# Three orders changed in a fused attention and recurrence stage: combine before maximum, turn before score, products between levels

**Profile.** One profiled execution on the slowest core, in us unless ns is written; L12 is line 12 of the kernel. 1 busy time (PEld: TensorE's weight loads), 2 busy tenths in 40 slices (PEclk: granted clock), 3 DMA queues, 4 the chain that ended last, 5 costly groups with the idle time before them and its releaser, 6 DMA issues. The chain is left out here.

```text
span 2696.0 us, 39209 instructions
## 1 busy us (share of the span) xinstructions
PE 2568.1 (95%) x15720; PEld 2146.5 (80%) x15720; DVE 1558.5 (58%) x1927; ACT 1143.7 (42%) x1917; POOL 901.5 (33%) x601
## 2 busy tenths in 40 slices
PE   7999999998897989897998999999999999999999
PEld 6888888887686868685887888887888887888887
DVE  5434343333676767776566666667666666356653
ACT  4434334332567777775564222324222223322221
POOL 4001100001515151503546545554555442236300
PEclk9999999999899999998999999999999999999999
DMA  4755555383544444217784433335333335777764
GB/s 159 264 181 192 188 203 202 126 264 122 126 102 115 106 115 106 76 40 238 231 288 156 117 87 106 107 112 195 106 102 112 91 106 173 265 259 278 241 202 130
DMA packets 343893, 430.79 MB, mean 160 GB/s; under 512 B 19232, under 2 KB 212768, under 8 KB 341024
## 3 DMA queue, kind: packets, MB, share of 16 engines
q1 hardware_dynamic: 343712, 428.29, 50.5%
HBM read 301.87 MB, written 129.50 MB: 160 GB/s over the span
## 5 line engine op out<-in xcount | busy, mean ns | idle before, releaser
L621 DVE TENSOR_TENSOR proj_w_lo<-proj_w_raw,proj_w_hi 128x2048 fp32r<-128x2048 f32 x56 | 128.9, 2302 | 230.4 <-ACT proj_w_hi L521 230.4
L768 PE MATMUL proj_prod<-proj_w_hi,proj_h_lo 128*128 128x512 f32 x640 | 250.0, 391 | 0.0
L1857 ACT ACTIVATE feed_a_hi<-lend_shared 128x1024 fp32r<-128x1024 f32 (+1 forms) x78 | 93.8, 1202 | 290.3 <-PE feed_v_bank L2161 142.0
L1164 ACT ACTIVATE att_expo<-att_ring,att_neg_max 128x1024 f32<-128x1024 f32 (+4 forms) x192 | 164.8, 862 | 73.6 <-DVE att_neg_max L1283 56.2
L2159 PE MATMUL feed_y_bank<-feed_b_hi,feed_a_hi 128*128 128x512 f32 x416 | 166.3, 400 | 16.8 <-DVE feed_results L2014 10.7
L1857 ACT ACTIVATE feed_a_hi<-ahead_full 128x1024 fp32r<-128x1024 f32 (+1 forms) x78 | 93.5, 1202 | 185.6 <-PE feed_y_bank L2161 137.3
L2161 PE MATMUL feed_y_bank<-feed_b_hi,feed_a_lo 128*128 128x512 f32 x416 | 164.8, 396 | 0.0
L2159 PE MATMUL feed_v_bank<-feed_b_hi,feed_a_hi 128*128 128x512 f32 x416 | 162.9, 392 | 1.1 <-DVE feed_results L2032 1.0
L1978 DVE TENSOR_TENSOR feed_a_lo<-lend_shared,feed_a_hi 128x1024 fp32r<-128x1024 f32 (+1 forms) x78 | 147.6, 1893 | 25.2 <-ACT feed_a_hi L1857 25.2
L2161 PE MATMUL feed_v_bank<-feed_b_hi,feed_a_lo 128*128 128x512 f32 x416 | 162.0, 389 | 0.0
L2160 PE MATMUL feed_v_bank<-feed_b_lo,feed_a_hi 128*128 128x512 f32 x416 | 161.8, 389 | 0.0
(11 more groups left out here) (337 smaller groups left out, 7313.3 us busy)
## 6 DMA issues: line engine op xcount, KB each, us to landing
proj_w_raw<-in_w_in_dram SPq DMA_DIRECT2D x56, 1024.0 KB, 6.5
lend_shared<-in_w_gate_dram SPq DMA_DIRECT2D x88, 256.0 KB, 4.0
ahead_full<-in_w_up_dram SPq DMA_DIRECT2D x88, 256.0 KB, 4.0
ff<-ahead_results SPq DMA_DIRECT2D x88, 256.0 KB, 2.6
ff<-ahead_ff_sum SPq DMA_DIRECT2D x66, 256.0 KB, 3.2
operands<-ahead_results SPq DMA_DIRECT2D x48, 256.0 KB, 3.1
lend_lent<-ff SPq DMA_DIRECT2D x28, 384.0 KB, 3.3
down_f_raw<-ff SPq DMA_DIRECT2D x28, 384.0 KB, 3.2
```

Source lines behind the costliest of these rows:

```text
L621: nc.vector.tensor_tensor(w_lo[n % 2][:], w_raw[n % 2][:], w_hi[n % 2][:].bitcast(F32), ALU.subtract).then_inc(w_lo_made, 1)
L768: last = pe.matmul(prod[t][:], lo[:, s, tile], wh[:, k, :], start=False, stop=stop)
L1164: nc.scalar.activation(expo[b][:, m, key:key + width], ring[:, bank * 512:bank * 512 + width], ACT.Exp, bias=neg_max[:, b, m:m + 1], accum ...
L1857: nc.scalar.activation(a_hi[:, first:end], full[g % 2][:, first:end], ACT.Copy).then_inc(a_hi_made, 1)
```

**Starting point.**

| | before |
|---|---|
| time, median of 3 runs | 2700.38 us |
| the profiled execution's own time | 2697.77 us |
| its span | 2696.0 us |
| TensorE matmul busy | 2568.1 us (95%) |
| VectorE busy | 1558.5 us (58%) |
| ScalarE busy | 1143.7 us (42%) |
| GpSimd busy | 901.5 us (33%) |

**Task.**

```python
def diff_attention(q, k, v, lam):
    mask = key_chunk[None, :] <= q_chunk[:, None]
    s = jnp.einsum('bhqd,bhkd->bhqk', q_blk, k)
    p = jax.nn.softmax(jnp.where(mask, s, -jnp.inf), axis=-1)   # two maps a head
    w = p[:, :, 0] - lam * p[:, :, 1]
    return jnp.einsum('bhqk,bhkv->bhqv', w, v)

def hgrn2_chunked(q, k, v, lf):
    ...
    scores = jnp.einsum('bhtk,bhsk,bhtsk->bhts', q_c, k_c, decay)
    o = einsum(scores, v_c) + einsum(q_c * jnp.exp(b_c), state)
    state = jnp.exp(b_last) * state + einsum(k_c * jnp.exp(b_last - b_c), v_c)
```

**Change tried.** On VectorE, `combine(s - 1)` is issued ahead of `maximum(s, 0)`. On TensorE, `turn(s - 1, g)` of the first two groups is issued ahead of `score(s, 1)`. On GpSimd, for the first head, the product of each level is issued in the level's iteration, where all were issued ahead of the first multiplication; the multiplication then waits for the product that it reads. ScalarE's order stays as it was.

```diff
                 if h == 0:
                     pool.wait_ge(rf_in, 16)
-                    for m in range(LEVELS):
-                        product(h, m)
                 for side in range(2):
                     pool.wait_ge(fill_done, filled(h, fill_at("diagonal", side, HALF - 1)))
...
                 for m in range(LEVELS):
+
+                    if h == 0:
+                        product(h, m)
                     for side in range(2):
...
                         if m:
+                            pool.wait_ge(whole_made, h * LEVELS + m)
                             pool.wait_ge(k_ready[side], h * LEVELS + m)
...
+                if 1 <= s <= TOTAL:
+                    combine(s - 1)
                 if live:
                     maximum(s, 0)
-                if 1 <= s <= TOTAL:
-                    combine(s - 1)
                 if fills:
                     read_fill(h, 2 * j)
...
                     fill(h, 2 * j)
+                for g in groups[:2]:
+                    turn(s - 1, g)
                 if live:
                     score(s, 1)
-                for g in groups[:2]:
-                    turn(s - 1, g)
                 if fills:
                     fill(h, 2 * j + 1)
```

**Outcome.** Change in run time: +0.88%.

| | before | after |
|---|---|---|
| time, median | 2700.32 us | 2721.86 us |
| span of the profiled execution | 2696.0 us | 2719.9 us |
| VectorE busy | 1558.5 us | 1572.2 us |
| TensorE busy | 2568.1 us | 2580.8 us |

The ratio is 1.0088, with a 95% interval of 1.0073 to 1.0103: by it the change costs about 24 us. One of the four launches after the change took 3240.09 us at a mean granted TensorE clock of 0.746; it is in the median and not in the ratio. The prediction was 2714 us, slower.

A forecast was written before the change was run, and what follows sets the result against it. It took TensorE as held by waits for combined maps in short rows, but nearly always busy in long rows, where the change makes a serial chain. 2700 + 36 - 20 - 2 = 2714 us, range 2688 to 2740.

The forecast's parts named there:

- the serial chain of the step: Step of 1664 columns: exponentials, combining, first maximum, exponentials, scores, second maximum run serially, 11.6 us against about 9.9 now.
- the long rows' loss: Long steps: 1 to 1.7 us lost in each of roughly eight per head, 9 us a head, 36 us in all.
- strongest way to a faster kernel: Second scores often find free banks; long rows lose only 6 us, short rows give 25; about 2681 us, chance of faster 0.22.
- The gain of the short rows: Short rows: maps combined ahead of the maximum are ready at the turn, so near 20 us over four heads is gained.
- TensorE's wait at the turn for the combined maps: Short rows: 4.8 us in five waits in one head's first half, near 20 us over four heads, most of it to go.
- The products, 2 us: First head's start: products made between the levels let its chain begin earlier, about 2 us gained.

**Why the prediction was right, and by how much it was short.**

**The main cause of the measured outcome is VectorE's new order in the rows of over 1024 columns: it puts combining on the serial chain of the step.** The prediction said that in long rows the exponentials, combining, first maximum, exponentials, scores and second maximum would run one after another, 11.6 us for the step of 1664 columns; it takes 11.38 us (10.02 before). With VectorE's order changed alone that step takes 11.39 us, and the kernel 2734.8 us. With the new orders kept, but combining cut to 128 columns in long rows, the kernel took 2690.1 us, less than before the change. With the new orders in short rows alone, so the old ones in the long rows, the step was back at 10.02 us and the kernel took 2686.7 us.

**The size of the long rows' loss, predicted at 36 us: close, and in part by luck.** The new orders in short rows only, with the products, gave a ratio of 0.9956, the whole change 1.0088; the difference, 0.0132 of 2700 us, is 35.6 us, and by the two intervals about 29 to 42 us. In the traces of these two kernels the first three heads differ by 9.3, 10.8 and 8.0 us, where 9 us a head was predicted. The prediction spread the loss as 1 to 1.7 us over about eight steps, and that isn't how it lies: in the third head the step of 1152 columns loses nothing (9.98 to 9.47 us), and that of 2048 columns 4.65 us (8.32 to 12.97 us). The last head's step of 1920 columns takes 15.73 us in place of 12.39 us in the other heads, 3.3 us that are in no term of the prediction.

**The prediction's strongest way to a faster kernel,** free banks that let the second scores start early and hide the serial chain behind TensorE's own work, did not happen in the steps of 1280 to 1920 columns: even at 1280 the step grew from 8.16 to 9.13 us. It is nearest to true at 1792 columns (11.41 to 11.87 us), the step with most of TensorE's own work, which filled all its 11.41 us before.

**The gain of the short rows, predicted at 20 us with 2 us more from the products: too large, and the step of the prediction that missed.** The new orders in short rows only, with the products, bring 12 us together, 7 to 17 us by the interval. The prediction took most of TensorE's wait at the turn for the combined maps, near 20 us over four heads, as gained. Over the stage this wait fell only from 23.5 us to 15.5 us. Why no more is gained is not settled; the rows show two things, and neither was tested apart.

The first is a stop of TensorE. With the new orders in short rows only, the second and third heads took 5.5 and 4.5 us less than before, near the 5 us a head that the prediction had; the first took 1.9 us less, and the last 3.8 us more. In the last head TensorE stopped within a row of small multiplications, with no wait for another engine in the trace, and the granted clock is 0.50 in the 6 us from 1088 us on:

```profile
1084.45 0.52 PE L1509 MATMUL rec_fill<-lend_shared 128*32 128x16 f32 x39
...
1088.70 0.53 PE L1509 MATMUL rec_fill<-lend_shared 128*32 128x16 f32 x25 [3.73 <-issue]
```

Stops of this kind in TensorE's work for the recurrence, before the change and then with the new orders in short rows only:

```profile
PE rec_fill L1504 <- issue: 4.4, 4, 2.1
PE rec_fill L1509 <- issue: 10.4, 7, 3.7
```

The steps of 640 and 768 columns there took 9.23 and 7.96 us, where the changed kernel's last head has 5.57 and 5.62 us: 6 us of what is missing in this one execution. Whether the stop comes in every execution is not known.

The second is GpSimd, which the prediction left out. Combining in the short rows now begins while GpSimd multiplies for the recurrence. Before, the combining of 512 columns in the third head ran free, as GpSimd's operation had just ended (1.31 us from 958.48):

```profile
958.48 1.31 POOL L1146 TENSOR_TENSOR lend_shared<-lend_shared,rec_whole 128x512 f32<-128x512 f32 x1
...
959.98 0.75 DVE L1297 SCALAR_TENSOR_TENSOR att_expo<-att_expo,att_ratio 128x512 f32<-128x512 f32 x1
```

After, the same operation falls on GpSimd's second one and takes 1.75 us:

```profile
971.47 1.34 POOL L1148 TENSOR_TENSOR lend_shared<-lend_shared,rec_whole 128x512 f32<-128x512 f32 x1
971.60 1.75 DVE L1299 SCALAR_TENSOR_TENSOR att_expo<-att_expo,att_ratio 128x512 f32<-128x512 f32 x1
```

Of combining's last two operations 7 were longer by over 0.5 us than their size asks for in the kernel before (7.5 us in all), 19 in the changed one, and 20 with the new orders in short rows only (20 us in all). But these meetings are in the second and third heads too, where the gain came near the prediction, so how much of the time they keep is open. The Trainium skill, in "SBUF — State Buffer" under "Who interferes with whom", says that a VectorE instruction with two SBUF inputs contends with a GpSimd one that reads SBUF, and that such contention is an exclusive lock. The rows agree: VectorE's operation ends 0.54 us after GpSimd's, and takes 0.75 us where it runs free.

**The products, 2 us: not shown.** Alone they gave a ratio of 0.9991, with an interval that holds 1.

**The sum.** The prediction had 36 - 20 - 2 = 14 us of loss, and 24 us were measured. Since the 35.6 us of the long rows are the difference between the other two measurements, 35.6 - 12 gives the 24 us by construction and checks nothing. The direction and the mechanism of the loss were right; the mis-sized term is the short rows' gain, 22 us with the products against 12 measured. The stated range, 2688 to 2740 us, also held the time before the change, so that the time fell into it says little.

**What to carry to other kernels.**

An operation that isn't needed at once is nearly free in the gap where its engine would wait for the next link of the chain, and ahead of that gap it lengthens the chain: here by 1.36 us of its 2.6 us in the step of 1664 columns, as TensorE's own work, and not the chain, had set the step's length. Before moving it forward, write down the chain of the step with it in both places. The same move can be right for one size and wrong for another: with the new orders in rows of up to 1024 columns alone the kernel is 0.44% faster, with them everywhere 0.88% slower. Two orders on two engines that feed one another are to be judged together: VectorE's alone cost 37 us, TensorE's alone 78 us, and both together, with the products between the levels, 24 us.

**What the runs showed of the hardware that had not been expected.**

A single tiny VectorE operation took 3.54 us in place of 0.22 us. It writes 128 x 1 from two tiles, and waited for GpSimd's gate multiplication, which ran from 1207.68 to 1212.25 us in the changed kernel:

```profile
1207.68 4.57 POOL L1125 TENSOR_TENSOR rec_o<-rec_o,rec_gate 128x2048 f32<-128x2048 f32 x1 [64.94 <-DVE rec_state L1330]
1208.34 0.16 DVE L1291 TENSOR_REDUCE att_total<-att_row_sum 128x2 f32<-128x4 f32 x1 [0.20 <-ACT att_expo L1166]
1208.53 0.17 DVE L1293 RECIPROCAL att_inv<-att_total 128x2 f32<-128x2 f32 x1
1208.73 3.54 DVE L1295 SCALAR_TENSOR_TENSOR att_ratio<-att_total,att_neg_lam,att_inv 128x1 f32<-128x1 f32 x1
1212.31 2.22 DVE L1299 SCALAR_TENSOR_TENSOR att_expo<-att_expo,att_ratio 128x1920 f32<-128x1920 f32 x1
```

The two operations with one input tile ahead of it passed at their usual length under the same multiplication; the one with two waited to its end. The same page and section of the Trainium skill states that a VectorE instruction with at most one SBUF input doesn't contend with GpSimd outside VectorE's 2-port modes; these rows agree.

TensorE's clock fell where the longer chain left it idle. In the changed kernel's last head it was busy for 1.31 us of 1212 to 1218 us, and in the 3 us behind, at the last scores, the granted clock is 0.50, the lower of its levels (1.2 GHz); 1.00 is back from 1224 us on:

```profile
1212.00:1218.00 6.00, 1.31 (x10) 0.86 (x8) 4.91 (x5) 0.99 (x1) 0.25 (x1) 0.79 0.00 0
1218.00:1221.00 3.00, 2.73 (x7) 2.15 (x8) 0.62 (x1) 2.95 (x8) 0.00 (x0) 0.50 0.00 0
...
1224.00:1232.00 8.00, 5.26 (x43) 4.59 (x42) 5.46 (x18) 7.22 (x20) 0.00 (x0) 1.00 0.00 0
```

With GpSimd's last gate multiplication made to wait, so that this meeting doesn't happen, the granted clock is still 0.66 in 1221 to 1226 us, so the meeting isn't the only cause; what else there is stays open.
